# Two row gathers of one GpSimd loop in the other order: the value gather ahead of the key gather

## The chip, the cores and the metric

The kernel runs on one NeuronCore of a Trainium2 chip. The metric is the device time of one launch in microseconds (us), as the median of several executions.

## What is computed

One decoder layer for a prompt of 1024 tokens and 32 sample tokens, in float32. Attention, a convolution branch and the mixing of the two stand in front. What matters here is the last and longest part, a mixture of 16384 small experts of which each token uses 128 (8 heads of 16):

```
q = (xb @ w_pq).reshape(PEER_BLOCK, PEER_HEADS, 2, HALF_KEY)
s = jnp.einsum('thpd,pnd->thpn', q, sub_keys)
sv, si = lax.top_k(s, TOPK)
...
tv, ti = lax.top_k(comb, TOPK)
eidx = jnp.take_along_axis(cidx, ti, axis=-1)
g = jax.nn.softmax(tv, axis=-1)
ue = exp_u[eidx]
ve = exp_v[eidx]
a = gelu(einsum('td,thkd->thk', xb, ue))
return einsum('thk,thkd->td', g * a, ve)
```

`exp_u` and `exp_v` have 16384 rows of 1024 floats. For each of the 1056 tokens 128 rows of each are fetched from HBM. After the experts comes a gated per-layer embedding, `h + (p @ w_ple) * sigmoid(rmsnorm(h) @ w_ple_gate)`, and a last norm.

## The kernel before

The program is written by hand for each engine, with semaphores. All of the stages ahead of `experts` are over by 1200 us. `experts` works on nine token tiles (eight of 128 prompt tokens and one of the 32 sample tokens, spread over the partitions). A tile of 128 tokens has eight **units** (tile x head), 66 units in all (`NUNIT`), and a unit has 16 **slots** `k`.

**Key side (U).** In `gather_u(n, k)` (L1913) GpSimd issues one indirect DMA that brings, for the 128 tokens of the tile, the row of `exp_u` that the token's k-th expert names: 128 partitions x 1024 floats, 512 KB. It goes to slot `r % 8` of a ring `exp_U` of eight buffers, `r = 16 n + k`. VectorE takes its dot product with the tokens in `dot(n)` (L2337), and that frees the buffer (`u_free`). GpSimd waits for that ahead of the gather eight slots on:

```
if r >= NU:
    pool.wait_ge(e["u_free"], r - NU + 1)
```

**Value side (V).** In `gather_v(v)` (L1930) GpSimd fetches for one token `v` its 128 rows of `exp_v`, also 512 KB, into a ring `exp_V` of eight buffers. TensorE multiplies four tokens together in `weigh` (L2056), once all four have landed, into two PSUM banks, and frees the four buffers (`v_free`); GpSimd waits for `v - 8`. Value gathers run `LAG = 136` slots behind, since a token's weights are ready only when all eight heads of its tile are. Once the keys are done the values use both rings.

**The order of the work around the change.** GpSimd executes in order. For each unit and slot it issues a key gather, then a value gather (L1935 to L1943). One *pair* is one slot's two gathers. TensorE runs the same loop over units and slots: after the slots with `k % 4 == 3` it does `weigh`, then a piece of other work (`front`), and at a unit's end the steps of a finished tile (`tail_step`): SUM, NORM, TURN (L2074, L2076), GATE0 and GATE1 (L2088, the gate product, L2091, the embedding product), PLE0, PLE1, ROOT2, FINISH, one or more units apart. VectorE's loop is, for a unit n: `pick(n + 2)` (the two top-16 searches, L2284 to L2327), `weights(n - 1)` (L2397, L2401), steps of the tail (L2416, L2435, L2437), then the 16 dot products of `dot(n)`. ScalarE's loop has `gelu(n - 1)` (L2183) ahead of the others, and the gate's sigmoid `open_gate` (L2229) at a unit's end. So `weights(n - 1)` needs `gelu(n - 1)`, and in ScalarE's order that stands behind the sigmoid of the unit before it.

Up to some 1830 us TensorE and VectorE also do the mixing and the scores of the later tiles in these loops: `late_out` (L1994), whose PSUM bank `late_sum` on VectorE (L2363) frees, `late_norm` (L2381) and `late_turn` (L2003). A piece takes one of three banks that was used three pieces ago, so at such a slot TensorE can wait for VectorE's `late_sum` one or two slots on.

SyncE loads scores (L1770), the tile's rows and the rest in an order of its own; `load_rows(t)` waits until TensorE has turned the tile before (`u3_turned`), and the load of scores for a later unit stands behind it.

Of the kernel before, what the change touches and what calls it, by code (L numbers as in the profile page):

```python
# [1568 lines left out]
def experts(nc, sh, io, attT, yT, mix_at, u2A, u2_at, wk, wk_at):  # L1569
# [5 lines left out]
    NUNIT = PH * NT + 2  # L1575
# [3 lines left out]
    def tile_of(n):  # L1579
        return min(n // PH, NT)  # L1580
# [32 lines left out]
    def v_slot(v):  # L1613
        if v < VX:
            return V, v % NV, v_in[v % NV], v // NV, v - NV
        at, lap = (v - VX) % (NU + NV), (v - VX) // (NU + NV)
        if at < NV:
            return V, at, v_in[at], VX // NV + lap, (v - NV if lap == 0 else v - NU - NV)
        return U, at - NV, u_in[at - NV], TOPK * NUNIT // NU + lap, (None if lap == 0 else v - NU - NV)
# [49 lines left out]
    with Scope(nc, "exp") as s:  # L1669
# [70 lines left out]
        def made(eng, *piece):  # L1740
            eng.wait_ge(e["piece_ready"], order[piece])
# [159 lines left out]
        @block.gpsimd  # L1901
        def _(pool):
            pool.iota(iota[:, :], [[1, NC_]], base=0, channel_multiplier=0, allow_small_or_imprecise_dtypes=True)\
                .then_inc(e["iota_made"], 1)

            def gather_u(n, k):
                r = TOPK * n + k
                if k == 0:
                    pool.wait_ge(e["idx_ready"], n + 1)
                if r >= NU:  # L1910
                    pool.wait_ge(e["u_free"], r - NU + 1)
                h = n - PH * tile_of(n)
                pool.indirect_dma_start(U[:, r % NU, :], None, io["exp_u"][0],  # L1913
                                        bass.IndirectOffsetOnAxis(idx[:, tile_of(n) % 2, h * TOPK + k:h * TOPK + k + 1], 0))\
                    .then_inc(u_in[r % NU], 16)

            def gather_v(v):
                t, j = min(v // P, NT), v - P * min(v // P, NT)
                if v == 0:
                    made(pool, "job", NFIRST - 1)  # L1920
                if j == 0:
                    pool.wait_ge(e["idxT_ready"], t + 1)
                ring, at, sem, lap, before = v_slot(v)
                if before is None:
                    pool.wait_ge(e["u_free"], TOPK * NUNIT)
                elif before >= 0:
                    pool.wait_ge(e["v_free"], before + 1)
                each = NS if t < NT else QS
                token = each * (j % 4) + j // 4
                pool.indirect_dma_start(ring[:, at, :], None, io["exp_v"][0],  # L1930
                                        bass.IndirectOffsetOnAxis(idxT[:, t % 2, token:token + 1], 0))\
                    .then_inc(sem, 16)

            for n in range(NTICK):
                if n == 5:  # L1935
                    made(pool, "job", NFIRST - 1)
                    pool.memset(spread[:, :, :], 0.0).then_inc(e["spread_zeroed"], 1)
                for k in range(TOPK):
                    if n < NUNIT:
                        gather_u(n, k)  # L1940
                    v = TOPK * n + k - LAG
                    if 0 <= v < NTOK:
                        gather_v(v)  # L1943

        @block.tensor
        def _(pe):
# [535 lines left out]
def program(nc, io):  # L2482
    with Scope(nc, "all") as s:
# [19 lines left out]
        with Scope(nc, "mix") as m:  # L2503
            attT, att_at = m.placed("attT", [P, AC, T])
            yT, y_at = m.placed("yT", [P, CK, T])
            with Scope(nc, "heads") as hd:
                gp, gs = hd.sb("gp", [P, CK, PAD + SEQ]), hd.sb("gs", [P, CK, BD, PAD + SD])
                qkvS = hd.sb("qkvS", [P, 3 * AC, NS])
                vtok, v_at = hd.placed("vtok", [P, NT + 1, AW])
                taps = conv_taps(sh, [hd.sem(f"conv_done{k}") for k in range(2 * CK)], gp, gs, yT)  # L2510
                pages = Pages(nc, hd, io)
                with Scope(nc, "qkv") as q:
                    qkvT, z = q.sb("qkvT", [P, 3 * AC, T]), q.sb("z", [H, T])
                    with Scope(nc, "norm") as n:
                        uT, u_at = n.placed("uT", [P, KD, T])
                        load_norm(nc, sh, io, uT)
                        project_inputs(nc, sh, io, uT, u_at, qkvT, z, gp, gs, att_at, y_at, v_at)
                    heads_prepare(nc, sh, io, z, qkvT, qkvS, vtok, pages, att_at)
                attention(nc, sh, io, qkvS, vtok, attT, taps, pages)
            region, u2_at = m.placed("first_u2", [P, 4, NS * NS])  # L2520
            u2A = m.over("u2A", [P, KD, TA], F32, u2_at)
            first_tokens(nc, sh, io, attT, yT, u2A)
            wk, wk_at = key_weights(nc, sh, io)
            experts(nc, sh, io, attT, yT, att_at, u2A, u2_at, wk, wk_at)
# [29 lines left out]
```

## Time and profile before

| what | value |
|---|---|
| median of 3 runs | 4300.56 us (4297.13 to 4308.62) |
| time of the profiled execution | 4299.5 us |
| its span, first to last instruction | 4297.8 us |
| TensorE busy | 2579.2 us (60%) |
| VectorE busy | 2405.7 us (56%) |
| GpSimd busy | 2190.7 us (51%) |
| ScalarE busy | 743.7 us (17%) |
| moved by DMA | 1402.91 MB, mean 326 GB/s |
| of which GpSimd's queue | 1112.72 MB |

The span is 1.7 us shorter than the device time of that execution. The shares of busy time are over the whole span. No engine is near full, but the DMA engines are in the part from 1500 us on, where the gathers run.

### The profile page before, as it was taken

The numbers are of one execution on the slowest core, as the hardware profiler recorded it, in microseconds if no ns is written. First come the engines' busy times: TensorE is split into PE (matmuls) and PEld (weight loads), VectorE is DVE, ScalarE is ACT, GpSimd is POOL, SyncE is SP. The second block draws the span as 40 slices with busy tenths as digits, with TensorE's granted clock in tenths as the row PEclk, the third lists the DMA queues.
The fourth block names the chain that finished last, engine by engine and source line by source line (L and its number), as shares of the span: only waits on it lengthen the run. The fifth ranks groups of instructions, "written<-read, shape, count | busy, mean of one in ns | idle before, by whom it ended". The sixth has DMA issues, their size and how long they took to land. (4 is left out here: it accounts for less than half of the span.)

```text
span 4297.8 us, 41421 instructions
## 1 busy us (share of the span) xinstructions
PE 2579.2 (60%) x12341; PEld 1278.0 (30%) x12341; DVE 2405.7 (56%) x7829; ACT 743.7 (17%) x1263; POOL 2190.7 (51%) x2274
## 2 busy tenths in 40 slices
PE   6994988989869867476633444343343343344366
PEld 5983645547636532122200110010010010011012
DVE  3013564533368967566665666667666767666401
ACT  2012634521112211111101111101010111111001
POOL 2222010014034566466666667767767767667672
PEclk9996988899989978788865656565566565565687
DMA  4109787594588999899999999999999999999994
GB/s 135 45 18 242 246 278 218 189 328 121 185 309 298 334 408 403 337 410 410 407 400 370 379 407 392 409 390 409 408 389 402 408 396 397 408 390 398 395 407 184
DMA packets 519863, 1402.91 MB, mean 326 GB/s; under 512 B 54799, under 2 KB 159944, under 8 KB 518358
## 3 DMA queue, kind: packets, MB, share of 16 engines
q0 software_dynamic: 308000, 1112.72, 66.2%
q1 hardware_dynamic: 206846, 278.96, 20.1%
q10 hardware_dynamic: 4800, 8.65, 0.5%
q8 instruction: 98, 1.61, 0.2%
q14 instruction: 119, 0.97, 0.1%
HBM read 1355.89 MB, written 44.63 MB: 326 GB/s over the span
## 5 line engine op out<-in xcount | busy, mean ns | idle before, releaser
L2337 DVE CUSTOM_DVE_ANT_0 exp_U<-exp_ps_x,exp_U 128x1024 f32<-128x1024 f32 x1056 | 1259.7, 1222 | 773.5 <-DMA exp_U<-in_exp_u,exp_idx 772.8
L2056 PE MATMUL exp_ps_y<-exp_V,exp_spread 128*32 128x512 f32 x3968 | 789.7, 936 | 1359.0 <-DMA exp_V<-in_exp_v,exp_idxT 1358.5
L1913 POOL DMA_INDIRECT exp_U<-in_exp_u,exp_idx x1056 | 1004.3, 951 | 526.0 <-DVE exp_dots L2337 272.4
L1930 POOL DMA_INDIRECT exp_V<-in_exp_v,exp_idxT x992 | 942.4, 950 | 495.9 <-issue 263.3
L2056 PEld LDWEIGHTS exp_ps_y<-exp_V,exp_spread 128*32 128x32 f32 x3968 | 155.3, 145 | 1929.1 <-issue 1928.2
L2323 DVE SCALAR_TENSOR_TENSOR exp_picked<-exp_iota,exp_tif,exp_cidx 128x70 f32<-128x70 f32 x1056 | 230.2, 288 | 2.3
L1267 POOL CAST first_w_high<-first_gate_w 128x1024 fp32r<-128x1024 f32 x16 | 19.6, 1224 | 329.6 <-DMA first_gate_w<-in_w_in 282.4
L1966 PE MATMUL exp_ps_w<-exp_late_keys,exp_late_u 128*128 128x512 f32 (+1 forms) x384 | 175.0, 609 | 0.0
L821 PE MATMUL att_ps_x<-all_ident,heads_pages 128*128 128x128 f32 x1024 | 143.0, 284 | 46.6 <-PEq L115 29.3
L335 PE MATMUL inproj_ps_b<-inproj_x_high,inproj_w_high 128*128 128x352 f32 x480 | 157.1, 327 | 17.9 <-POOL inproj_w_low L324 17.9
L984 ACT ACTIVATE att_kT<-att_ps_x 128x512 f32<-128x512 f32 x256 | 139.8, 598 | 151.1 <-PE att_ps_x L821 151.1
L337 PE MATMUL inproj_ps_b<-inproj_x_high,inproj_w_low 128*128 128x352 f32 x480 | 156.2, 325 | 0.0
L336 PE MATMUL inproj_ps_b<-inproj_x_low,inproj_w_high 128*128 128x352 f32 x480 | 155.3, 324 | 0.0
L629 DVE SCALAR_TENSOR_TENSOR mix_yT<-heads_gp,all_wdw,mix_yT 128x1024 f32<-128x1024 f32 x120 | 153.1, 1276 | 0.1
L788 POOL DMA_DIRECT2D att_logits<-decay_rows x32 | 22.6, 707 | 254.0 <-ACT att_kT L1012 233.0
L821 PEld LDWEIGHTS att_ps_x<-all_ident,heads_pages 128*128 128x128 f32 x1024 | 118.0, 146 | 78.9 <-issue 40.2
L2088 PE MATMUL exp_ps_w<-exp_w_gate,exp_u3T 128*128 128x512 f32 x288 | 134.7, 622 | 1.5 <-ACT exp_u3T L2221 1.5
L2183 ACT ACTIVATE exp_act_dots<-exp_dots 128x16 f32<-128x16 f32 x66 | 14.2, 216 | 630.3 <-DVE exp_dots L2337 629.8
L1976 PE MATMUL exp_ps_w<-exp_late_u,exp_late_w 128*128 128x336 f32 x352 | 109.0, 465 | 13.9 <-DVE exp_late_m L2350 13.9
L2229 ACT ACTIVATE exp_sg<-exp_ps_w 128x512 f32<-128x512 f32 x18 | 10.7, 597 | 579.6 <-PE exp_ps_w L2088 579.6
L2435 DVE TENSOR_TENSOR exp_mix<-exp_ps_w,exp_sg 128x512 f32<-128x512 f32 x18 | 12.3, 686 | 166.3 <-PE exp_ps_w L2091 166.3
L1966 PEld LDWEIGHTS exp_ps_w<-exp_late_keys,exp_late_u 128*128 128x128 f32 (+1 forms) x384 | 68.4, 183 | 112.4 <-issue 112.4
(327 smaller groups left out, 4011.3 us busy)
## 6 DMA issues: line engine op xcount, KB each, us to landing
heads_pages<-in_cache_k SPq DMA_DIRECT2D x256, 256.0 KB, 3.8
heads_pages<-in_cache_v SPq DMA_DIRECT2D x256, 256.0 KB, 4.9
exp_U<-in_exp_u,exp_idx POOLq DMA_INDIRECT x1056, 9.0
exp_V<-in_exp_v,exp_idxT POOLq DMA_INDIRECT x992, 8.9
inproj_w<-in_w_in SPq DMA_DIRECT2D x20, 512.0 KB, 3.9
first_gate_w<-in_w_in SPq DMA_DIRECT2D x16, 512.0 KB, 6.5
keys_w<-in_w_pq SPq DMA_DIRECT2D x16, 512.0 KB, 7.1
key_weights<-keys_wk SPq DMA_DIRECT2D x4, 2048.0 KB, 8.4
```

Of the source, the lines that this page charges most:

```text
L335: pe.matmul(out, wh[:, k, :], high[:, k, cols(c)], start=k == 0, stop=False)
L336: pe.matmul(out, wh[:, k, :], low[:, k, cols(c)], start=False, stop=False)
L337: last = pe.matmul(out, wl[:, k, :], high[:, k, cols(c)], start=False, stop=k == KD - 1)
L629: ins = dve.scalar_tensor_tensor(out=y, in0=x, scalar=wc, in1=y, op0=ALU.mult, op1=ALU.add)
L821: last = pe.transpose(xt[c % 2][:, p * P:(p + 1) * P], ring[:, r, p, c * P:(c + 1) * P], sh.ident[:, :])
L984: act.activation(kT[:, q % 2, c, :], xt[i][:, :], ACT.Copy).then_inc(x_copied[i], 1)
L1913: pool.indirect_dma_start(U[:, r % NU, :], None, io["exp_u"][0], bass.IndirectOffsetOnAxis(idx[:, tile_of(n) % 2, h * TOPK + k:h * TOPK + ...
L1930: pool.indirect_dma_start(ring[:, at, :], None, io["exp_v"][0], bass.IndirectOffsetOnAxis(idxT[:, t % 2, token:token + 1], 0))\
L1966: last = pe.matmul(out[0:n, :], x[:, k, tok], w[:, q % 2, k, :], start=k == 0, stop=k == KD - 1)
L2056: x = pe.matmul(yb[f][g * NS:(g + 1) * NS, :], spread4[:, g, m, :], ring[:, at, f * 512:(f + 1) * 512], start=m == 0, stop=final, skip_gro ...
L2323: st.did(dve.scalar_tensor_tensor(out=picked[:, k % 4, :], in0=iota[:, :], scalar=tif[:, k:k + 1], in1=cidx[:, :], op0=ALU.is_equal, op1=A ...
L2337: dve.tensor_tensor_reduce(out=row, in0=xb[:, :], in1=row, scale=1.0, scalar=0.0, op0=ALU.mult, op1=ALU.add, accum_out=dots[:, n % 2, k:k ...
```

## The change

The two calls in the slot's loop on GpSimd change places. What each does, and what it waits for, stays.

```
                 for k in range(TOPK):
-                    if n < NUNIT:
-                        gather_u(n, k)
                     v = TOPK * n + k - LAG
                     if 0 <= v < NTOK:
                         gather_v(v)
+                    if n < NUNIT:
+                        gather_u(n, k)
```

GpSimd's order at the place where the first value gather stands (U rows are key gathers, L1913, V rows are value gathers, L1930), before:

```order
L1937 MEMSET exp_spread 128x4096
L1913 DMA exp_U<-in_exp_u,exp_idx 128x1024 x57
L1930 DMA exp_V<-in_exp_v,exp_idxT 128x1024
L1913 DMA exp_U<-in_exp_u,exp_idx 128x1024
L1930 DMA exp_V<-in_exp_v,exp_idxT 128x1024
```

and with the change:

```order
L1937 MEMSET exp_spread 128x4096
L1913 DMA exp_U<-in_exp_u,exp_idx 128x1024 x56
L1930 DMA exp_V<-in_exp_v,exp_idxT 128x1024
L1913 DMA exp_U<-in_exp_u,exp_idx 128x1024
L1930 DMA exp_V<-in_exp_v,exp_idxT 128x1024
```

The first value gather stands one gather earlier, and from there on the two kinds alternate as before.

GpSimd's order where the key gathers end, before (the value gathers that go to the key ring are the rows exp_U<-in_exp_v):

```order
L1913 DMA exp_U<-in_exp_u,exp_idx 128x1024
L1930 DMA exp_V<-in_exp_v,exp_idxT 128x1024 x9
L1930 DMA exp_U<-in_exp_v,exp_idxT 128x1024 x8
L1930 DMA exp_V<-in_exp_v,exp_idxT 128x1024 x8
```

and with the change:

```order
L1930 DMA exp_V<-in_exp_v,exp_idxT 128x1024
L1913 DMA exp_U<-in_exp_u,exp_idx 128x1024
L1930 DMA exp_V<-in_exp_v,exp_idxT 128x1024 x8
L1930 DMA exp_U<-in_exp_v,exp_idxT 128x1024 x8
L1930 DMA exp_V<-in_exp_v,exp_idxT 128x1024 x8
```

The last key gather now stands behind the value gather of its pair. The orders of the other four engines do not change.

## Rows read from the trace of the kernel before

**Rows 1.** The page: busy time of each engine.

```profile
PE 2579.2 (60%) x12341; PEld 1278.0 (30%) x12341; DVE 2405.7 (56%) x7829; ACT 743.7 (17%) x1263; POOL 2190.7 (51%) x2274
```

**Rows 2.** Windows: span, length, busy of PE, PEld, DVE, ACT, POOL, PEclk, DMA share, GB/s.

```profile
1493.00:4055.00 2562.00, 1177.80 (x4755) 342.84 (x4755) 1675.96 (x5801) 297.35 (x456) 1749.37 (x1844) 0.67 1.01 397
2650.00:2820.00 170.00, 59.10 (x267) 12.68 (x263) 115.96 (x410) 15.43 (x25) 123.89 (x130) 0.56 1.03 409
```

**Rows 3.** The page, groups of GpSimd: busy us, mean ns of one | idle before, releaser.

```profile
L1913 POOL DMA_INDIRECT exp_U<-in_exp_u,exp_idx x1056 | 1004.3, 951 | 526.0 <-DVE exp_dots L2337 272.4
L1930 POOL DMA_INDIRECT exp_V<-in_exp_v,exp_idxT x992 | 942.4, 950 | 495.9 <-issue 263.3
```

**Rows 4.** Timeline at 3165 us: start, duration, engine, line [idle before <-releaser].

```profile
3159.20 1.22 DVE L2337 CUSTOM_DVE_ANT_0 exp_U<-exp_ps_x,exp_U 128x1024 f32<-128x1024 f32 x1 [1.31 <-DMA exp_U<-in_exp_u,exp_idx]
...
3160.59 3.64 PE L2056 MATMUL exp_ps_y<-exp_V,exp_spread 128*32 128x512 f32 x16 [6.57 <-DMA exp_V<-in_exp_v,exp_idxT]
...
3164.17 7.87 PE L2088 MATMUL exp_ps_w<-exp_w_gate,exp_u3T 128*128 128x512 f32 x16
...
3172.07 0.60 ACT L2229 ACTIVATE exp_sg<-exp_ps_w 128x512 f32<-128x512 f32 x1 [44.02 <-PE exp_ps_w L2088]
...
3173.68 1.92 PE L2056 MATMUL exp_ps_y<-exp_V,exp_spread 128*32 128x512 f32 x16
...
3173.98 0.22 ACT L2183 ACTIVATE exp_act_dots<-exp_dots 128x16 f32<-128x16 f32 x1
...
3174.29 0.23 DVE L2401 SCALAR_TENSOR_TENSOR exp_wt<-exp_act_dots,exp_grec,exp_ge 128x16 f32<-128x16 f32 x1 [4.77 <-issue]
...
3175.77 1.22 DVE L2337 CUSTOM_DVE_ANT_0 exp_U<-exp_ps_x,exp_U 128x1024 f32<-128x1024 f32 x1
...
3177.26 0.94 POOL L1913 DMA_INDIRECT exp_U<-in_exp_u,exp_idx  x1 [3.32 <-DVE exp_dots L2337]
```

**Rows 5.** Waits, 2380 to 3950 us: us in total, times, longest.

```profile
DVE exp_wt L2401 <- issue: 54.8, 12, 5.4
...
POOL exp_U L1913 <- DVE exp_dots L2337: 95.8, 154, 5.8
```

**Rows 6.** Windows around two of the twelve late sigmoids, columns of rows 2.

```profile
2826.00:2852.00 26.00, 11.51 (x53) 3.15 (x55) 17.23 (x40) 5.06 (x7) 17.25 (x19) 0.67 1.01 391
...
3855.00:3881.00 26.00, 12.42 (x55) 3.43 (x57) 16.76 (x29) 5.06 (x7) 16.34 (x18) 0.70 0.91 342
```

**Rows 7.** TensorE's waits for VectorE, 1600 to 2000 us.

```profile
PE exp_ps_w L2003 <- DVE exp_late_x L2363: 33.4, 3, 19.2
...
PE exp_ps_w L1994 <- DVE exp_late_x L2363: 19.1, 1, 19.1
```

**Rows 8.** Timeline around the wait at 1758 us.

```profile
1751.28 0.94 POOL L1913 DMA_INDIRECT exp_U<-in_exp_u,exp_idx  x1 [0.30 <-issue]
...
1756.46 1.22 DVE L2337 CUSTOM_DVE_ANT_0 exp_U<-exp_ps_x,exp_U 128x1024 f32<-128x1024 f32 x1 [1.46 <-DMA exp_U<-in_exp_u,exp_idx]
...
1758.35 9.33 PE L1994 MATMUL exp_ps_w<-exp_late_w_out,exp_late_m 128*128 128x512 f32 x16 [19.11 <-DVE exp_late_x L2363]
...
1770.66 0.94 POOL L1930 DMA_INDIRECT exp_V<-in_exp_v,exp_idxT  x1 [18.44 <-PE exp_ps_y L2056]
```

**Rows 9.** Windows around the waits at 1758 us and 1807 us.

```profile
1752.00:1778.00 26.00, 19.65 (x71) 7.35 (x72) 12.75 (x68) 4.07 (x6) 5.90 (x7) 0.79 0.44 158
1800.00:1824.00 24.00, 9.79 (x39) 3.13 (x40) 12.36 (x21) 3.77 (x6) 9.46 (x11) 0.57 1.03 412
```

**Rows 10.** Timeline: VectorE waits for scores, GpSimd behind it.

```profile
2346.66 0.49 DVE L2284 MAX8 exp_sv<-exp_scores 128x8 f32<-128x128 f32 x2 [16.30 <-DMA exp_scores<-score_rows]
...
2357.47 0.94 POOL L1913 DMA_INDIRECT exp_U<-in_exp_u,exp_idx  x1 [14.67 <-DVE exp_dots L2337]
```

**Rows 11.** Timeline row and window, where key gathers have ended.

```profile
4060.36 0.94 POOL L1930 DMA_INDIRECT exp_V<-in_exp_v,exp_idxT  x1 [5.55 <-PE exp_ps_y L2056]
...
4055.00:4075.00 20.00, 9.19 (x48) 1.87 (x48) 1.71 (x5) 1.36 (x2) 11.29 (x12) 0.70 0.88 329
```

## The prediction

> **What bounds the kernel now.** I read the page first, then windows by stage, then the timeline of single waits. Over the whole span no engine is above 60% busy [rows 1], so the bound has to be looked for by stage. From 1493 us, where the first value gather starts, to 4055 us, where the last dot products run, the DMA share is 1.01 and the rate 397 GB/s; in a stretch with no disturbance it is 1.03 and 409 GB/s [rows 2]. So DMA sets the pace: one gather is 128 x 4096 B = 524288 B, which at 409 GB/s takes 1.28 us, a pair 2.56 us. The stage loses 2562 x (1 - 397/409) = 75 us against the undisturbed rate. Only a change in those 75 us, or at the ends, can show.
>
> GpSimd has almost no reserve to make good such a loss. A gather occupies it for 0.95 us [rows 3], and with the 0.30 us before each next one that the timeline shows [rows 8] it issues one per 1.25 us, against the 1.28 us that a transfer takes. What it once waits beyond the short backlog is lost for good.
>
> One repeated wait is the best seen [rows 4]. The last key row of a unit has landed at 3159.20 (a dot product starts), the last value rows at 3160.59 (`weigh` starts), one transfer later. TensorE then does the gate product from 3164.17, ScalarE its sigmoid at 3172.07, and only behind it the gelu at 3173.98, for which VectorE's L2401 has waited 4.77 us. The first dot product of the next unit starts at 3175.77, and GpSimd, which stood at the key gather eight slots on for 3.32 us, issues it at 3177.26. Twelve such waits of L2401 stand between 2380 and 3950 us, 54.8 us in all; GpSimd waits 95.8 us for dot products there in 154 times, nearly all of the other 142 the usual 0.30 us, which leaves some 95.8 - 142 x 0.30 = 53 us in the twelve, 4.4 us each [rows 5]. The windows of 26 us laid around the twelve have rates from 342 to 391 GB/s, 367 in the mean; the two ends are shown [rows 6]. At the ends that is a loss of 26 x (1 - 342/409) = 4.3 us and 26 x (1 - 391/409) = 1.1 us, in the mean 2.7 us, together 32 us.
>
> **The change, part by part.** Nothing is added or removed: 1056 key and 1056 value gathers, the same waits on the same semaphores. Number the places of GpSimd's order. Before, slot r has its key gather at place 2r and its value gather at 2r+1; now the other way round. From one key gather to the next there are two places before and after, the same between two value gathers. So no ring becomes deeper or shallower, and a wait that closes within one kind (values waiting for `weigh`, which waits for values; keys for dot products) stays. What moves is one kind against the other: values by one place forward, keys by one back. Each transfer lands 1.28 us after the one before it, so a value row now lands 1.28 us earlier and its key row 1.28 us later.
>
> *First, waits in which VectorE waits for TensorE.* The last value rows of the unit land 1.28 us earlier, so gate product, sigmoid, gelu and the first dot product come 1.28 us earlier. The key gather that waits for it has moved one place (1.28 us) down the order. Together 2.56 us of the block go; blocks of some 4.1 us net become some 1.5 us. The value gather that now stands ahead of the blocked one needs buffers that the `weigh` at 3173.68 frees (1.92 us, to 3175.60 [rows 4]); moved 1.28 us earlier that is 3174.32, and the key gather 1.25 us behind it is then at about 3175.9, not later than its own dot product allows (3177.26 - 1.28 = 3175.98). So the value gather does not take the gain away. What is won is 2.56 us or what DMA loses there, whichever is less: with the loss of each of the twelve windows (1.1 to 4.3 us) cut at 2.56 the sum is **26.5 us**. Bounds: 12 x 2.56 = 30.7 us if all of it counts, and nothing if the value gather blocks as long as the key gather did.
>
> *Second, the one long wait of VectorE for scores* [rows 10]: 16.30 us at 2346.66, GpSimd blocked for 14.67 us. The load stands on SyncE behind a wait for TensorE's turn of the tile, which follows the unit's last `weigh`. The same shift, fully exposed: **2.6 us** won (bounds 0 and 2.6).
>
> *Third, the end of the keys.* At 4060.36 a value gather waits 5.55 us for TensorE, with 20 x (1 - 329/409) = 3.9 us of DMA lost [rows 11]. The values it waits for land one place earlier, its own place is the same (of 2112 gathers the same number stand ahead of it): **1.3 us** won. From there on the order is the same, and the work behind the last gather too.
>
> *Fourth, the waits the other way*, in which TensorE waits for VectorE: four, 33.4 + 19.1 = 52.5 us, up to 1830 us [rows 7]. In [rows 8] TensorE starts L1994 at 1758.35, right after L2363 that follows the dot product at 1756.46, whose key row had just landed. The value gather behind it starts only at 1770.66, after 18.44 us. Now that key row lands one place later, and the blocked value gather stands one place earlier, so 2.56 us are added. Of the four, three show a hole in the DMA rate (16 us at the one shown [rows 8, 9]) and pay in full: **7.7 us** lost. At the fourth, 1807 us, the rate stays 412 GB/s, since loads of SyncE fill it [rows 9]; I take 0 there, bound 2.56.
>
> *Covered.* The pauses in which VectorE picks (about 10 us a unit) block no gather beyond the 0.30 us in undisturbed stretches [rows 2], and that loop is keys alone; its cover is the key ring. Where a unit's or tile's first gather needs indices, they are made one unit ahead, 16 x 2.56 = 41 us. Both cost nothing.
>
> Sum: 26.5 + 2.6 + 1.3 - 7.7 = 22.7 us won. The profiled execution took 4299.5 us (span 4297.8 and 1.7 outside it), 1.1 us under the median of the three runs. 4299.5 - 22.7 = 4276.8, against the median 4277.9, so **4278 us**.
>
> The Trainium skill (Perfetto Trace Analysis, Identifying the Most-Contended Engine) says to find the most contended unit and work on that first; read as a rule for this change, it speaks against it, because reordering leaves DMA's bytes as they are. By it the sum would be zero. The 397 against 409 GB/s [rows 2] is the room that is left.
>
> **The rivals.**
>
> *No effect.* The shift could come to nothing if transfers did not land in the order of issue, or if the value gather, now at the head, blocks for as long. The trace speaks against both [rows 4]: key row and value rows land 1.39 us apart, about one transfer, in their order, and `weigh` frees its buffers 1.66 us before GpSimd moved. The gains of the first kind would be gone, as those of the second, and the fourth kind's loss too, since it rests on the same shift: 4300 us. Chance 0.18. Against the order of landing stands also the Trainium skill (DMA: Bandwidth & Descriptors, Two DMAs through the same engine are not ordered): descriptors of one queue start in order but may finish out of it. By it the time is that of this rival; the trace shows the order kept at that place [rows 4].
>
> *Half.* The first kind's block is not 2.56 but about 1.3 us shorter, if VectorE's order (pick, then L2401) turns out to depend on its own later start: 12 x 1.28 = 15.4, + 2.6 + 1.3 - 7.7 = 11.6 us won, 4289 us. Chance 0.12.
>
> *Slower.* TensorE's waits for VectorE become the deciding kind. Their place is the mixing stretch up to 1830 us and each start of a tile, where `turn_weights` needs the last unit's weights. Price 2.56 us each: 4 x 2.56 = 10.2 us in the stretch, and up to 8 x 2.56 = 20.5 us at the tiles. It decides if the first kind gives less than 10.2 us, because the value gather blocks. For it: the four waits are there and fully serial [rows 7, 8]. Against it: at the tiles' starts no such wait is in the trace, and VectorE is ready about half a unit ahead. Time 4300.6 + 10.2 = 4311 us, with the tiles up to 4331. Chance 0.08.
>
> **How the numbers follow.** The forecast has 0.62, own range 4268 to 4287. It reaches down to the case in which the twelve give 30.7 and the mixing stretch costs one or two waits less. About 0.3% of this kernel, 12.9 us, is what a measurement can tell from no change: faster is under 4287.7, slower over 4313.5 by the bound, though I count the whole last rival as slower. The half case lies on the border, two parts of its 0.12 with faster, one with same. Faster 0.62 + 0.08 = 0.70, same 0.18 + 0.04 = 0.22, slower 0.08. To hold 8 in 10 the range must take in the half case and no effect, so 4266 to 4301; left out are the slower rival and the outer edges, some 0.15.
>
> **What would show it.** In the new profile: the twelve waits of L2401 near 2 us each instead of 4.6, their total under 30 us; GpSimd's waits for dot products down by some 25 us, in part as waits of 0.3 to 1 us at L1930 for TensorE; the windows around them at 395 GB/s or more; the last dot product and the last `weigh` of a unit in the other order, `weigh` first; the wait for scores near 13.7 us, the block at 4060 near 5.5 us but 1.3 us earlier; TensorE's four waits for VectorE longer, 63 us against 52.5. Wrong it is if the L2401 waits stay at 4.6 us (landing order not moved), if the blocks go over to L1930 in full, or if the four waits grow by much more than 2.56 us each.

## The result, and the profile after

Medians of 17 runs of each kernel: 4294.61 us (4287.76 to 4304.49) with the change, 4302.34 us (4290.93 to 4308.62) before. The ratio is 0.9982, 95% interval 0.9976 to 0.9989: 7.7 us faster, between 5 and 10. The forecast had 22.7 us faster, 4278 us. The profiled execution took 4293.52 us, span 4291.1.

The page of the changed kernel, busy time of each engine and GpSimd's two groups (to [rows 1, 3]):

```profile
PE 2571.0 (60%) x12341; PEld 1273.7 (30%) x12341; DVE 2409.5 (56%) x7829; ACT 743.5 (17%) x1263; POOL 2197.1 (51%) x2274
...
L1913 POOL DMA_INDIRECT exp_U<-in_exp_u,exp_idx x1056 | 1008.1, 955 | 485.9 <-issue 234.0
L1930 POOL DMA_INDIRECT exp_V<-in_exp_v,exp_idxT x992 | 944.1, 952 | 523.3 <-PE exp_ps_y L2056 275.6
```

The work is the same. The idle time ahead of the key gathers (L1913) is down from 526.0 to 485.9 us, that ahead of the value gathers (L1930) is up from 495.9 to 523.3.

The timeline of the changed kernel at the late sigmoid of [rows 4]:

```profile
3165.92 1.88 PE L2091 MATMUL exp_ps_w<-exp_w_ple,exp_p_turned 128*128 128x512 f32 x4
3166.12 0.60 ACT L2229 ACTIVATE exp_sg<-exp_ps_w 128x512 f32<-128x512 f32 x1 [43.97 <-PE exp_ps_w L2088]
...
3167.73 1.92 PE L2056 MATMUL exp_ps_y<-exp_V,exp_spread 128*32 128x512 f32 x16
...
3168.34 0.23 DVE L2401 SCALAR_TENSOR_TENSOR exp_wt<-exp_act_dots,exp_grec,exp_ge 128x16 f32<-128x16 f32 x1 [1.72 <-issue]
...
3169.82 1.22 DVE L2337 CUSTOM_DVE_ANT_0 exp_U<-exp_ps_x,exp_U 128x1024 f32<-128x1024 f32 x1
3169.91 0.95 POOL L1930 DMA_INDIRECT exp_V<-in_exp_v,exp_idxT  x1 [1.10 <-PE exp_ps_y L2056]
...
3171.31 0.95 POOL L1913 DMA_INDIRECT exp_U<-in_exp_u,exp_idx  x1 [0.45 <-DVE exp_dots L2337]
```

Read the brackets. L2401 waits 1.72 us where it waited 4.77, and the key gather 0.45 where it waited 3.32. But the value gather right ahead of it now waits 1.10 us for a buffer that `weigh` frees. The block has become shorter and has in part moved from one ring to the other: the two waits together are 1.55 us, where 3.32 and the usual 0.30 stood. That is 2.07 us less at this place, of the 2.56 forecast.

Waits between 2380 and 3950 us, changed kernel (to [rows 5]):

```profile
DVE exp_wt L2401 <- issue: 22.7, 11, 3.4
...
POOL exp_V L1930 <- PE exp_ps_y L2056: 109.1, 114, 6.4
POOL exp_U L1913 <- DVE exp_dots L2337: 66.5, 168, 3.5
```

and the one row of the kernel before that [rows 5] leave out, which turned out to matter:

```profile
POOL exp_V L1930 <- PE exp_ps_y L2056: 75.7, 79, 4.9
```

By these totals GpSimd waits 29.3 us less for key buffers and 33.4 us more for value buffers. Such totals mislead a little: the gap of 0.30 us that stands ahead of every gather is booked to a releaser or to "issue", and the rise of the values holds 35 more gaps. So take the waits of 1 us and more alone, counted in GpSimd's timeline over that stretch. There were 12 ahead of key gathers (51.5 us) and 24 ahead of value gathers (52.0 us); now there are 7 (17.0 us) and 38 (69.2 us). The keys gave 34.5 us, and the values took half of it back. All gaps of GpSimd together, whatever their releaser, fell from 462 to 450 us in the same 1570 us.

Windows of the changed kernel (columns of [rows 2]): the whole stretch, three of the twelve late sigmoids, and the start of a tile:

```profile
1493.00:4055.00 2562.00, 1176.49 (x4771) 340.08 (x4771) 1680.55 (x5806) 298.70 (x458) 1755.70 (x1845) 0.67 1.01 398
...
2822.00:2848.00 26.00, 11.99 (x55) 3.48 (x57) 18.68 (x59) 5.06 (x7) 18.50 (x20) 0.68 1.03 407
2865.00:2891.00 26.00, 13.09 (x60) 3.65 (x58) 19.67 (x56) 5.06 (x7) 17.11 (x18) 0.71 0.96 363
3163.00:3189.00 26.00, 11.65 (x56) 3.47 (x58) 18.67 (x60) 5.06 (x7) 18.80 (x20) 0.75 1.02 407
...
3660.00:3680.00 20.00, 6.30 (x32) 0.98 (x25) 14.22 (x73) 3.18 (x5) 13.63 (x15) 0.50 0.96 355
```

In the same windows around the twelve, the loss against the undisturbed rate (409.6 GB/s, one gather in 1.28 us) fell from 32.4 to 15.4 us. In five of the six tiles the first sigmoid is nearly healed, as at 2822 (407 GB/s); the second, as at 2865 (363), is not. Between these windows the loss rose from 8.7 to 16.8 us, as at 3660, where the kernel before had 408 GB/s at the same place. The net is 8.9 us (the sums come from the rates of all these windows, not only those shown), and from the first of the twelve to the last the trace is 7.4 us shorter (1505.55 to 1498.17).

The other places, changed kernel: TensorE's waits for VectorE from 1600 to 2000 us, the wait for scores, and GpSimd behind it and at the end of the keys (to [rows 7, 10, 11]):

```profile
PE exp_ps_w L2003 <- DVE exp_late_x L2363: 43.4, 3, 22.6
PE exp_ps_w L1994 <- DVE exp_late_x L2363: 23.8, 2, 22.7
```

```profile
2350.51 0.49 DVE L2284 MAX8 exp_sv<-exp_scores 128x8 f32<-128x128 f32 x2 [13.22 <-DMA exp_scores<-score_rows]
...
2361.32 0.94 POOL L1913 DMA_INDIRECT exp_U<-in_exp_u,exp_idx  x1 [10.89 <-DVE exp_dots L2337]
...
4052.99 0.94 POOL L1930 DMA_INDIRECT exp_V<-in_exp_v,exp_idxT  x1 [5.52 <-PE exp_ps_y L2056]
```

Each wait came out within 4 us of its forecast: 66.1 us in the four (and 1.1 in a new fifth) against 63, 13.22 against 13.7, 5.52 against 5.5.

### The profile page after: what moved, and what is told of

The parts are those of the page before. It is cut to its first block, busy times and chain, and to the rows that moved or that the text cites. A ratio compares the mean times of both kernels' runs of the same rounds, so it can differ in the third digit from the quotient of the medians.

```text
span 4291.1 us, 41421 instructions
## 1 busy us (share of the span) xinstructions
PE 2571.0 (60%) x12341; PEld 1273.7 (30%) x12341; DVE 2409.5 (56%) x7829; ACT 743.5 (17%) x1263; POOL 2197.1 (51%) x2274
## 4 chain that ended last, share of the span: by engine, by line
DMA 29%; POOL 14%; PE 12%; DVE 10%; issue 7%; SPq 1%; ACT 0%; DVEq 0%; ACTq 0%; PEldq 0%; POOLq 0%
DMA exp_U<-in_exp_u,exp_idx 14%; DMA exp_V<-in_exp_v,exp_idxT 13%; POOL exp_V L1930 7%; POOL exp_U L1913 6%; PE exp_ps_y L2056 6%; DVE exp_U L2337 5%; PE exp_ps_w L2088 3%; DVE exp_picked L2323 1%; PE exp_ps_w L1966 1%; DMA exp_U<-in_exp_v,exp_idxT 1%; PE exp_ps_w L1976 1%; SPq L1828 1%; POOL exp_U L1930 1%; DMA keys_wk<-key_weights 1%; DVE exp_si L2287 0%
## 5 line engine op out<-in xcount | busy, mean ns | idle before, releaser
L1913 POOL DMA_INDIRECT exp_U<-in_exp_u,exp_idx x1056 | 1008.1, 955 | 485.9 <-issue 234.0
L1930 POOL DMA_INDIRECT exp_V<-in_exp_v,exp_idxT x992 | 944.1, 952 | 523.3 <-PE exp_ps_y L2056 275.6
L335 PE MATMUL inproj_ps_b<-inproj_x_high,inproj_w_high 128*128 128x352 f32 x480 | 157.1, 327 | 17.9 <-POOL inproj_w_low L324 17.9
L1994 PE MATMUL exp_ps_w<-exp_late_w_out,exp_late_m 128*128 128x512 f32 (+1 forms) x192 | 88.9, 617 | 23.8 <-DVE exp_late_x L2363 23.8
```

Source lines behind the costliest of these rows:

```text
L335: pe.matmul(out, wh[:, k, :], high[:, k, cols(c)], start=k == 0, stop=False)
```

## The experiments

All ratios are against the kernel before, which had medians of 4299.0 to 4301.5 us beside them; what is won or lost is taken from the ratio, and its interval is 4 to 7 us to each side.

**Which stretch pays.** Value first only late, and only early:

```
e1:  ahead = n >= 16      e2:  ahead = n < 16
     if not ahead: gather_u(n, k)
     gather_v(v)
     if ahead: gather_u(n, k)
```

> The value gather goes first only from unit 16 on (after 1830 us, when the mixing stretch is over); ahead of that the order is the old one. Theory A (the shift by one place costs in TensorE's four waits for VectorE, 5.7 us by the landing times of the changed kernel's trace, and gains later): 5 to 6 us faster than the change, so about 13 us faster than before (4289 against 4302). Theory B (the mixing stretch costs nothing net, since the DMA engines make it good before 2300 us): same as the change, about 8 us faster than before. In the trace TensorE's four waits for VectorE stay at 52.5 us in A and B; the twelve waits of L2401 come down to some 23 us in both.

> The other part alone: value gather first only in units 0 to 15, the old order from unit 16 on. Theory A: slower than before by about 5 to 6 us (4308 against 4302), TensorE's four waits for VectorE near 66 us instead of 52.5, the twelve waits of L2401 unchanged at 55 us. Theory B: within 2 us of before.

e1: 4287.13 us, 0.9967 (0.9958 to 0.9977), 14 us won. e2: 4304.55 us, 1.0010 (1.0000 to 1.0021), 4 us lost. So the mixing stretch costs what was forecast within the interval, and the late part, forecast at 26.5 + 2.6 + 1.3 = 30.4 us, gives half of that (10 to 18 us). The failed term is in the late part.

**More places, or none needed.** e3 and e7 leave the first 16 units as before and from unit 16 on put the value gather first and further ahead: three places in place of one in e3, seven in e7. e4 leaves the order of before and takes the cause away: ScalarE does the gelu ahead of the gate's sigmoid. For that the last four steps of a tile (PLE0 to FINISH) also come one unit later. The lines are abridged.

```
e3:  v = TOPK * n + k - LAG + (1 if n >= 16 else 0)     # e7: 3
e4:  if 1 <= n <= NUNIT: gelu(n - 1)
     if n == tail_step(t, GATE0) + 1: open_gate(t, 0)
     if n == tail_step(t, GATE1) + 1: open_gate(t, 1)
     TAIL = (1, 2, 3, 4, 5, 6, 7, 8, 9)               # was (1, 2, 3, 4, 5, 5, 6, 7, 8)
```

> From unit 16 on the value gather goes first and one slot further ahead: three places instead of one. If what is left of the waits of L2401 (22.7 us in eleven with the change) is what still costs, they go to almost nothing and the kernel gains up to another 13 us over the late-only order (about 4277). If the value ring takes over as the limit (GpSimd waits for weigh instead), the gain over the late-only order is under 3 us and GpSimd's waits at L1930 for TensorE grow by as much as those at L1913 for VectorE shrink.

> The order of the gathers is that of before; instead ScalarE does the gelu of a unit ahead of the gate's sigmoid, and VectorE adds the embedding one unit later, in tiles 0 to 6. So the twelve waits of L2401 go away altogether, and with them GpSimd's twelve blocks. If the byte loss in the windows around them (32 us in all) is lost time, the kernel gains 25 to 32 us (4270 to 4277). If only the landing of the rows counts, which the shift improved by 15 us where the prediction had 26.5, it gains 12 to 18 us (4284 to 4290).

> As e3, but the value gathers run three places further ahead in place of one (from unit 16 on), seven places nearer than in the kernel before. Theory V (at three places no block of VectorE holds the key gathers, what is left is the value ring): within 3 us of e3, which was 21 us faster than before, or slower than e3 since GpSimd waits longer for a free value buffer. Rival (each place still buys its 1.28 us at each of the 14 waits of VectorE): another 4 places by 1.28 us at the scores wait and the tile boundaries, 5 us or more below e3.

e3: 4279.96 us, 0.9951 (0.9936 to 0.9966). e7: 4281.02 us, 0.9951 (0.9938 to 0.9965). e4: 4287.85 us, 0.9969 (0.9958 to 0.9980). Waits of e4, 2380 to 3950 us:

```profile
POOL exp_V L1930 <- PE exp_ps_y L2056: 104.7, 112, 5.2
...
POOL exp_U L1913 <- DVE exp_dots L2342: 69.6, 188, 3.5
```

In e4 no L2401 wait over 0.2 us is left, and yet it wins only 13 us (9 to 18), not the 32 of the windows. Its gather order is that of before, and still the wait for values rises from 75.7 to 104.7 us, nearly as with the change (109.1); of waits of 1 us and more it is 67.0 us, from 52.0. So the new order is not needed to make these value waits. The reading that fits is that they were covered: GpSimd issues in order, and while it stood at a key gather, `weigh` went on freeing value buffers. Take the key wait away, and the value wait behind it comes to light. That the four later steps of e4 add to its value waits was not tested.

The bytes tell the same. Laid around e4's twelve sigmoids, the windows of 26 us lose only 6 us in all, but the stretches between them lose 21, where the kernel before lost 9; e3 has 8 and 21. What the windows gain, the stretches between them in good part give back.

**The scores' hole.** SyncE's `load_rows(1)` comes one unit later, so that unit 28's scores don't stand behind it.

```
-        return tail_at(t) - 2 if t else tail_at(t)
+        return tail_at(t) - (2 if t > 1 else t)
```

> The gather order of before; only SyncE's load_rows(1) comes one unit later, so that the scores of unit 28 are not queued behind its wait. Theory P (a hole in which the queues run dry is lost time, whatever the byte loss of short holes): the wait for scores (16.3 us in the kernel before, with the byte rate near zero for some 9 us) goes, and the kernel is 8 to 11 us faster than before, ratio about 0.998. Rival (the hole is made good later, as most of the byte loss of the sigmoid blocks was): 0 to 3 us, ratio 0.9995.

4297.69 us, 0.9984 (0.9975 to 0.9993): 7 us won (3 to 11). Windows over the hole, the kernel before, then e5:

```profile
2345.00:2370.00 25.00, 3.64 (x16) 0.68 (x16) 21.59 (x91) 1.68 (x3) 9.48 (x11) 0.50 0.71 254
```

```profile
2350.00:2375.00 25.00, 7.28 (x32) 1.36 (x32) 15.49 (x50) 5.55 (x9) 15.63 (x18) 0.55 1.03 405
```

The hole was 25 x (1 - 254/409) = 9.5 us. It is gone, and 7 us is near that, though the interval is wide.

**Everything together.** e6 is e3 + e4 + e5.

> Three changes at once: value gather first and one place further from unit 16 on (as e3), ScalarE's gelu ahead of the gate sigmoid (as e4), and load_rows(1) one unit later (as e5). Theory V (e3 and e4 take the same 13 us from the twelve blocks, and the value ring sets what is left): gelu first adds nothing to e3's 19 us, the scores part adds what three places have not already taken, 3 to 6 us: 22 to 26 us faster, ratio about 0.9945. Rival (the two cures add): 30 us or more, ratio 0.993 or less.

4277.14 us, 0.9952 (0.9939 to 0.9966): by the ratio no more than e3 alone, and far from the 41 us that the three would have if they added up. The cures draw on one pot.

**Is it SyncE's burst, the value ring, or TensorE?** Three tries at what is left (the edits abridged):

```
e8 (on e1):   load_x(t + 1) at n == PH * t + 4      # was + 1
e9 (on e3):   NU, NV = 7, 9                          # was 8, 8
e10 (on e3):  gate and per-layer products of tiles 0 to 7: one matmul each,
              # the other seven, and all others of the per-layer product, are left out
```

> As e1 (value gather first from unit 16 on), and SyncE loads each next tile's normed rows (512 KB) three units later, away from the score loads and the y store at the tile's start. Theory B (the gain is given back at tile boundaries because these loads come in one burst while GpSimd waits for a free value buffer): 5 to 8 us below e1, ratio to before about 0.9950. Rival (the same bytes have to be moved in any case, and the queues are never dry there): within 2 us of e1, ratio 0.9965.

> As e3 (from unit 16 on the value gather comes first and one place further), with one of the 16 row buffers moved from the key ring to the value ring (7 and 9). Theory V (once VectorE's waits are gone, GpSimd's waits for a free value buffer, 120 us in 127 waits in e3, set what is left): those waits shrink, and the kernel is 3 to 8 us below e3 (e3 was 20 us below before), ratio 0.993 to 0.994. Rival (there is no spare buffer in either ring: the two gathers alternate, and a key buffer less makes GpSimd wait for VectorE just as long): the same as e3 or up to 10 us slower than it, ratio 0.995 to 0.998.

> As e3, with TensorE's gate and per-layer products of tiles 0 to 7 cut to one matmul each in place of eight and two or more (so the output of those rows is wrong in the gated part). Theory T (the byte loss of some 28 us that stays in units 28 to 65 when no block of VectorE is left comes from weigh being held behind the tail's products on TensorE, which keeps value buffers full): 5 to 10 us below e3. Rival (it comes from transfers that land late, not from TensorE): within 2 us of e3, ratio 0.995.

e8: 4289.75 us, 0.9971 (0.9961 to 0.9980), as e1; the burst is not it. e9: 4280.36 us, 0.9954 (0.9941 to 0.9968), as e3. The waits of e3, then of e9, 2380 to 3950 us:

```profile
POOL exp_V L1930 <- PE exp_ps_y L2061: 120.5, 127, 4.1
...
POOL exp_U L1913 <- DVE exp_dots L2342: 73.8, 232, 0.8
```

```profile
POOL exp_U L1919 <- DVE exp_dots L2348: 124.6, 114, 6.3
POOL exp_V L1936 <- PE exp_ps_y L2067: 17.9, 39, 3.1
```

One buffer moved turns e3's 120.5 us of value waits into 17.9, and 73.8 us of key waits into 124.6, and the time doesn't move: the two kinds of wait stand in for each other. e10: 4270.31 us, 0.9931 (0.9917 to 0.9944), 9 us under e3, which looks like its theory. The traces say otherwise: from the dot product of slot 255 to that of slot 1055 e3 takes 2168.4 us and e10 2168.6. What e10 wins in its trace lies outside: 10.6 us behind the last key, and 4.6 ahead of slot 255, where no shortened product stands yet (the first starts at 2371.1). TensorE's products are not what holds the middle stretch.

**Blocks added by hand.** If a wait of 4.6 us costs its byte loss, twelve more should cost 28 us. e11 adds twelve blocks of VectorE to the kernel before, e12 to the changed one.

```
+  if any(n == tail_at(t) + x for t in range(2, 6) for x in (0, 2, 7)):
+      for _ in range(4):
+          st.link(dve.tensor_tensor(mix[:, :], gfin[:, :], gfin[:, :], ALU.mult))
   if n < NUNIT:
       dot(n)
```

> The gather order of before, with 12 blocks of four extra VectorE operations of 128x1024 (some 4.6 us each) put ahead of the dot products of 12 units that had no late sigmoid (units 32, 34, 39, 40, 42, 47, 48, 50, 55, 56, 58, 63). Theory L (such a block costs what its byte loss says, about 2.4 us each): 24 to 30 us slower than before, ratio 1.006 to 1.007. Rival F (a block's loss is made good in part, 1.1 us each as e4 showed by removing twelve): 10 to 15 us slower, ratio 1.003.

> The same 12 blocks in the changed kernel. The forecast's sum (one place saves 2.56 us at each block that holds the key gathers): the blocks cost 0 to 5 us there, so this kernel is within 0.1% of the changed one, ratio to before about 0.9985. Rival F (a block costs 1.1 us at the old places and half of it or more is still lost at the new ones): 6 to 12 us slower than the changed kernel, ratio 1.000 to 1.001.

e11: 4308.42 us, 1.0013 (1.0002 to 1.0023): 6 us for the twelve (1 to 10). e12: 4298.43 us, 0.9990 (0.9981 to 0.9999), 3 us over the change. Both theories of e11 had it too dear. Its waits and two of its windows:

```profile
POOL exp_U L1913 <- DVE exp_dots L2337: 117.0, 137, 9.7
POOL exp_V L1930 <- PE exp_ps_y L2056: 45.5, 58, 3.9
```

```profile
3053.20:3079.20 26.00, 10.88 (x48) 2.02 (x48) 19.95 (x31) 1.08 (x1) 17.56 (x19) 0.67 1.02 404
3180.50:3206.50 26.00, 10.64 (x52) 2.17 (x50) 17.49 (x30) 4.88 (x7) 17.93 (x19) 0.61 1.00 381
```

The totals of the key waits grow by 21 us, and those of the value waits shrink by 30: the same cover from the other side. The first window holds an added block, the second a late sigmoid of before, and their GpSimd rows are:

```profile
3058.23 0.95 POOL L1913 DMA_INDIRECT exp_U<-in_exp_u,exp_idx  x1 [3.24 <-DVE exp_dots L2337]
...
3185.51 0.94 POOL L1913 DMA_INDIRECT exp_U<-in_exp_u,exp_idx  x1 [2.71 <-DVE exp_dots L2337]
```

The longer wait loses 0.4 us of bytes, the shorter 1.8. So the length of a wait alone does not give its price.

But the twelve blocks are not alike, and the expectation has one of them wrong. Unit 32 does have a late sigmoid, and there the block comes on top of the old wait:

```profile
2620.05 0.23 DVE L2401 SCALAR_TENSOR_TENSOR exp_wt<-exp_act_dots,exp_grec,exp_ge 128x16 f32<-128x16 f32 x1 [4.94 <-issue]
...
2622.98 4.99 DVE L2479 TENSOR_TENSOR exp_mix<-exp_g_final 128x1024 f32<-128x1024 f32 x4
...
2629.51 0.94 POOL L1913 DMA_INDIRECT exp_U<-in_exp_u,exp_idx  x1 [9.70 <-DVE exp_dots L2337]
```

```profile
2624.50:2650.50 26.00, 7.73 (x33) 1.54 (x33) 19.00 (x30) 4.34 (x7) 14.77 (x16) 0.50 0.77 277
```

That is a loss of 8.4 us, where the kernel before has 363 GB/s and 3.0 at this place. These 5.4 us alone are as much as e11's whole 6. The other eleven blocks take VectorE 5 us too, but make GpSimd wait only 0.7 to 3.2 us, and their windows lose 6.1 us together, 0.6 each. The waits that e4 took away were 3.2 to 5.8 us at GpSimd. So e11 does not price a wait of that length in a free place. What makes a wait dear?

**A load ahead of it?** e13 lets SyncE's row loads come two units later, no longer 40 to 50 us ahead of the sigmoids (`rows_at` returns `tail_at(t)`), e14 does it on e1, e15 adds twelve loads of 512 KB (and a wait of ScalarE for them ahead of the gate's sigmoid in tiles 2 to 6), e16 these and e11's blocks.

> The gather order of before; SyncE loads each tile's residual rows (512 KB) two units later than before, so that they no longer come 40 to 50 us ahead of the late sigmoids. Theory M (GpSimd issues a gather in 1.25 us and the DMA lands one in 1.28, so it hardly regains a lost microsecond: a hold by VectorE costs time only when a load by SyncE has just pushed the value landings back and cost GpSimd some 5 us, as at 3142 and 3154 us): the sigmoid units lose less, and the kernel gains 5 to 10 us beside the 7 us that e5 had for the scores, ratio 0.996 to 0.997. Rival H (the hold alone costs its byte loss): only e5's 7 us, ratio 0.9984.

> As e13, with the value gather first from unit 16 on (as e1, which was 14 us below before). Theory M: the two cures overlap, 20 to 23 us below before, ratio 0.9950. Rival H: they add, e1's 14 and the 4 us of the scores that e1 has not taken: 18 us, ratio 0.9958; the two differ by little here, and this run serves more as a version to keep.

> The gather order of before, with 12 extra loads of 512 KB by SyncE, each as the dot products begin of the unit ahead of one in which e11 had a block. By bytes alone (12 x 1.28 us) it is 15 us slower than before, ratio 1.0036; both theories expect this, and M a few us more (the held value gathers), up to 1.0050.

> e15's 12 loads and e11's 12 blocks of VectorE together. Theory M (a hold costs its byte loss only when a load came shortly ahead of it): the blocks, which cost 5.6 us in all in e11, cost 20 to 30 us on top of e15, ratio 1.009 to 1.011. Rival A (load and block add): 5 to 6 us on top of e15, ratio 1.005.

e13: 4299.04 us, 0.9998 (0.9989 to 1.0008). e14: 4284.74 us, 0.9967 (0.9957 to 0.9976). e15: 4322.21 us, 1.0051 (1.0037 to 1.0066). e16: 4325.21 us, 1.0061 (1.0045 to 1.0076), 4 us over e15. Block and load add up in e16, as its rival A had it, and e13 and e14 gain nothing by the later loads, where theory M had 5 to 10 us: the load is not the partner. e13's trace has no wait for scores either, as e5's, and yet its time is that of before. So e5's 7 us may be less than they look; why e13 lacks them stays open.

**TensorE's products ahead of it?** e17 adds to e11 a gate-like block on TensorE in 11 of the units, e18 is that block alone.

```
+  if n + 1 == tail_at(t) + x and n >= 33:      # at the end of TensorE's unit
+      pe.wait_ge(e["mixed"], 2 * done + 2)
+      8 matmuls of wg into wb[0], 2 of wp into wb[1]
```

> e11's 12 blocks of VectorE, and on TensorE an extra gate-like block (8 + 2 matmuls of 128x512, some 9.7 us, results unused) at the end of the unit ahead of 11 of them, where in a unit with a late sigmoid the gate's own products stand. Theory C (a hold costs its byte loss only where TensorE keeps value buffers full while VectorE keeps key buffers full, so that together too few gathers are in flight): 20 to 28 us slower than before, ratio 1.005 to 1.0065. Rival A (the two add, each nearly free): 6 to 10 us slower, ratio 1.0015 to 1.0025.

> The kernel before with the 11 extra blocks of TensorE alone, and no block of VectorE. Theory C: TensorE alone costs little, 0 to 5 us in all, ratio 1.000 to 1.001. A rival T2 (it is TensorE's block alone that costs, whatever VectorE does): 20 us or more, ratio 1.005, the same as e17.

e18: 4300.34 us, 0.9997 (0.9987 to 1.0007), nothing. e17: 4319.11 us, 1.0047 (1.0032 to 1.0061), 20 us where the parts alone have 6 and 0. By the times the theory of the coincidence holds. By the trace it does not. Two added blocks of e17, windows and GpSimd's rows:

```profile
3053.10:3079.10 26.00, 11.73 (x55) 2.59 (x53) 19.92 (x31) 1.02 (x1) 17.48 (x19) 0.66 1.02 408
2925.30:2951.30 26.00, 7.27 (x36) 1.37 (x32) 19.88 (x31) 0.00 (x0) 16.06 (x17) 0.67 0.89 332
```

```profile
3058.07 0.94 POOL L1913 DMA_INDIRECT exp_U<-in_exp_u,exp_idx  x1 [3.24 <-DVE exp_dots L2346]
```

```profile
2930.33 0.94 POOL L1913 DMA_INDIRECT exp_U<-in_exp_u,exp_idx  x1 [6.23 <-DVE exp_dots L2346]
```

Both have TensorE's block ahead of VectorE's. The first costs nothing. In the second TensorE's block also stood ahead of the turn of the tile's indices, VectorE waited another 3.3 us for it, and GpSimd 6.23 in place of 3.24; 26 x (1 - 332/409) = 4.9 us are lost. Three such units (waits of 6.23, 6.23 and 5.77 us) lose 4.9 + 4.7 + 4.4 = 14.0 us, and a fourth behind 3950 us (5.98 us) another 4.6; in e11 these four lost 2.3. That is about what e17 has above e11 (0.0034 of 4300, 15 us), though the two profiled executions lie only 5.1 us apart (spans 4311.6 and 4316.7). So TensorE's block costs nothing as such; the dear units are those in which it makes VectorE late. But the length of the wait is not the rule either, as another added block of e17 shows:

```profile
3319.15 0.94 POOL L1913 DMA_INDIRECT exp_U<-in_exp_u,exp_idx  x1 [4.39 <-DVE exp_dots L2346]
```

```profile
3314.15:3340.15 26.00, 10.57 (x52) 2.12 (x50) 19.32 (x30) 4.34 (x7) 16.66 (x18) 0.63 1.03 409
```

The wait of 4.39 us is longer than seven of the twelve at the late sigmoids of before, and the rate stays at its full 409 GB/s.

## Why the prediction was wrong in its size

- *Bound by DMA, GpSimd without reserve in its pace.* Nothing here speaks against it; the rate went from 397 to 398 GB/s.
- *One place each way, 2.56 us at each crossing wait.* Right: L2401 waits 22.7 us in 11 times against "under 30", the key waits fell by 29 against 25, scores and mixing as above. The shifts rest on rows landing in the order of issue, and they came out at each of these places. By the Trainium skill (DMA: Bandwidth & Descriptors, Two DMAs through the same engine are not ordered) they need not land so; the shifts found here need no other order.
- *First term, 26.5 us.* **This step failed**, in two places. It said that a wait "that closes within one kind" stays as it is, and that the value gather "does not take the gain away". At the place it worked out this nearly holds (2.07 of 2.56 us). But over the stretch the waits of 1 us and more ahead of value gathers rose by 17 us, half of what the keys gave; e4 shows such a rise with the old order too, e9 and e11 that it also goes the other way. A sum over one releaser's waits counts time in which GpSimd would have stood for the other ring. And it took a window's byte loss for what the wait costs: with all twelve waits gone e4 won 13 us, not 32. In the changed kernel these windows gained 17 us and the rest lost 8, net 9 where 26.5 stood.
- *Scores 2.6 us, end of the keys 1.3 us.* The scores' wait moved by 3.1 us. Neither term was timed by itself.
- *Mixing stretch, 7.7 us lost.* e2 lost 4 us (0 to 9), and the four waits grew by 13.6 us where 10.2 was forecast. Both fit the term, without fixing its size.
- *The rival "half"* (11.6 us) was nearest in time, but not for its reason: the L2401 waits fell by 2.6 us each, not by 1.3. The Trainium skill (Perfetto Trace Analysis, Identifying the Most-Contended Engine) says to optimise the most contended engine first. The prediction read that as a price of zero for a reordering that leaves DMA's bytes as they are; the 7.7 us say that it is worth what keeps DMA fed, and e3's 20 us that one place was not all.

What stays open is why short waits cost bytes in the units with late sigmoids, and which waits do. One reading would be that waits close together add up against a backlog of some 3 us: 31 and 43 us ahead of the 2.71 us in e11 GpSimd had waited 2.39 and 2.68 us for value buffers, and at 1.25 us a gather against 1.28 it regains only about 1 us in the 34 gathers of 43 us. It does not hold everywhere: the 4.39 us in e17 came 44 us after a wait of 6.23 and lost nothing.

The version to keep is e3: some 20 us faster than before, 13 more than the change, with less in it than e6.

## What to carry to other kernels

When one engine issues in order for two rings, add up its waits for both before pricing a change: a wait for one covers waits for the other, and only their net is to be had. Do not take the byte loss beside a wait for its price; remove the wait and time it. Here twelve waits with 2.7 us of loss each gave 1.1 us each when they were gone. When you add waits to test a price, check in the trace that the added ones are as long, and stand as free, as you meant: in e11 eleven were shorter than the old ones, and the twelfth lay on top of one. And read the trace of an experiment whose time confirms a theory: e10 and e17 did so for another reason.

## What the hardware showed that was not expected

A single wait of GpSimd of 3.2 us left the rate at 404 to 408 GB/s, one of 4.39 us at 409, one of 6.2 us took it to 332 over 26 us. When it does fall it stays low for some 10 us after GpSimd goes on: in the kernel before, with the gather of 3177.26 issued, the five windows of 2 us from 3177.77 on had 324, 303, 356, 322 and 348 GB/s, and the next 406. And twelve more loads of 512 KB (e15) cost 22 us (16 to 28), where their bytes at 409 GB/s are 15.4; what ScalarE's added wait has in this was not tested.

In the chain from the gate's sigmoid to the gelu, part of the time is a table load of ScalarE. In the kernel before it takes 1.28 of the 1.91 us from 3172.07 to 3173.98:

```profile
3172.69 1.28 ACT L2183 ACT_TABLE_LOAD   x1
```
